# Modulation weights as plain fp32 blocks in four column groups, placed in the linear stages

## Chip, cores, metric

The kernel runs on one core of a Trainium2 chip. The metric is the device time of one execution in microseconds, the median of the runs shown. Engines are named as in the profile: PE (TensorE), PEld (its weight loads), DVE (VectorE), ACT (ScalarE), POOL (GpSimd), SP (SyncE, which only issues transfers here).

## The reference, cut

Two sequences of 256 tokens (latent `x`, context `ctx`), width 1024, pass through two layers with adaptive modulation (an mLSTM mixer, then latent attention, each with a convolutional feed-forward), and then through a second model that the change doesn't touch. What matters here is the modulation: for each layer, 6 parts of 1024 values from each of two conditions.

```python
def _modulation(cond, w, b):
    m = jax.nn.silu(cond) @ w + b
    return jnp.split(m[:, None, :], 6, axis=-1)
def _modulate(x, shift, scale):
    return x * (1 + scale) + shift
for i in range(DEPTH):       # DEPTH = 2
    ml = _modulation(c, ada_w[i], ada_b[i])   # six parts of 1024
    mc = _modulation(c_ctx[None, :], ada_w[i], ada_b[i])
    hl = _modulate(x, ml[0], ml[1])
    hc = _modulate(xc, mc[0], mc[1])
    ...                                                 # the mixer: mLSTM in layer 0
    x = _layer_norm(ALPHA * x + ml[2] * yl, ...)
    f = _conv_ffn(_modulate(x, ml[3], ml[4]), ...)
    x = _layer_norm(ALPHA * x + ml[5] * f, ...)
    ...                                                 # the same for the context
```

`ada_w` is 2 x 1024 x 6144 in fp32, 50 MB, and each weight serves only two vectors.

## The kernel before

**Weights as a stream.** All weight matrices come through one ring. SP loads blocks of 128 partitions by 1024 fp32 values (512 KB) into four raw slots (`sp_weights`, L352). ACT writes the upper part of a block in the fast fp32r format (`split_hi`, L340), DVE the remainder (`split_lo`, L349); both go into rings of four (`SPLIT`). A raw slot is free again when DVE has split it; a split slot when PE has used it (`w_used`). ACT runs three blocks ahead of PE (`AHEAD`): in the loop over chunks it splits up to block n+3 before it waits for chunk n's matmuls and copies its result out of PSUM. A product takes three fp32r matmuls per 128 inputs (upper x upper, upper x remainder, remainder x upper).

**Linear stages.** `pe_fm` (L371) computes 128 outputs x 512 tokens per chunk, with 8 x 128 inputs per weight block, lines 382 to 384; `pe_tm` (L423) computes 128 tokens x 256 outputs, four PSUM banks per chunk, lines 437 to 439. The first layer's mixer has the stages og (16 chunks, one block each), up (16, one each), v (`pe_tm`, 8 chunks of four blocks), qk (16 chunks of two blocks, with the gates' steps between), and the mixing itself (`pe_mlstm`, L1110): for each of four heads the scores, a weighing by DVE, ACT and POOL, sums, the squares of the head before, and the products with v.

**Banks.** PSUM has eight banks. `Banks` hands out seven in the order in which they were given back; the eighth (`ADA`) collects modulation. `pe_open` makes PE wait until the bank's last use has been emptied. In `pe_tm`, PE opens all four banks of a chunk before its first matmul; in `act_tm` ACT empties them (L707 in v) after the chunk's last matmul.

**Modulation.** `pe_ada(a)` makes 256 of 6144 columns for one layer: two blocks of 4 x 128 inputs by 256 columns, split like all weights, and eight matmuls per block (L554, L555) with a stationary tile in which columns 0 to 3 hold the two conditions' upper and lower parts. ACT copies four rows out (L568), PE turns them by two tiny transposes into the bank `ADA` (L540), and DVE adds the parts and the bias (L588 to L593) once a group of tiles is done. 48 such tiles: 8 before og, 8 in v and 16 in qk (one after each chunk), 4 at the entry of the mixing and 3 in each head, just ahead of its products with v:

```python
for h in range(4):
    ...
    pe_sums(e, h)
    if h:
        pe_head_squares(e, h - 1)
    for a in range(36 + 3 * h, 39 + 3 * h):
        pe_ada(e, a)
    ...
    pe_mix(e, h)
```

The order of each engine's work is written out by hand in this way; the engines run the same sequence of stages and meet at semaphores. SP's queue holds the weight loads in PE's order of use. POOL waits for the finished modulation (`mod_made`) before it modulates the context's half.

Of the kernel before, what the change touches and what calls it, by code (L numbers as in the profile page):

```python
# [14 lines left out]
P = 128  # L15
D = 1024
# [31 lines left out]
par_pe x_pe pads cond cond_hi cond_lo par_scaled wg_hi wg_lo  # L48
ada_turned mod_made mod_lat mod_ctx mod_hi mod_lo
# [75 lines left out]
class Weights:  # L125


    def __init__(self):
        self.blocks = []
        self.span = {}  # L130
        self.landed = []
        self.total = [0] * RAW
        self.hi = self.lo = 0

    def add(self, key, w, k0, nk, segs):
# [3 lines left out]
        self.total[n % RAW] += 16 * len(segs)  # L139
        self.landed.append(self.total[n % RAW])  # L140
        return n

# [53 lines left out]
def program(nc, I, out):  # L196
    with ExitStack() as ctx:
# [15 lines left out]
        emptied = [ctx.enter_context(nc.semaphore(f"emptied{i}")) for i in range(7)]  # L213
        pbank = [ctx.enter_context(nc.psum_tensor(f"bank{i}", [P, 512], F32)) for i in range(8)]
        ADA = pbank[7]
# [4 lines left out]
        bank, wts = Banks(7), Weights()  # L220
# [6 lines left out]
        ST = T(CONST + 4352, [P, 8, 2])  # L227
        STS = T(AUX, [P, 160], F32R)
        ROWS = [T(AUX + 640 + 1024 * i, [4, 256]) for i in range(2)]
# [101 lines left out]
        def split_hi(e, upto):  # L331

            while wts.hi < min(upto, len(wts.blocks)):
                n = wts.hi
                wts.hi += 1
                m = wts.size(n)
                e.wait_ge(raw_in[n % RAW], wts.landed[n])
                if n >= SPLIT:
                    e.wait_ge(s["w_used"], n - SPLIT + 1)
                e.activation(whi[n % SPLIT][:, 0:m], raw[n % RAW][:, 0:m], ACT.Copy).then_inc(s["w_hi"], 1)  # L340

        def split_lo(e, upto):

            while wts.lo < min(upto, len(wts.blocks)):
# [4 lines left out]
                e.tensor_tensor(wlo[n % SPLIT][:, 0:m], raw[n % RAW][:, 0:m], whi[n % SPLIT][:, 0:m].bitcast(F32),  # L349
                                ALU.subtract).then_inc(s["w_split"], 1)  # L350

        def sp_weights(e):  # L352
            for n, (w, k0, nk, segs) in enumerate(wts.blocks):
                if n >= RAW:
                    e.wait_ge(s["w_split"], n - RAW + 1)
                width = sum(c for _, c in segs)
                dst = raw[n % RAW][:, 0:nk * width].rearrange("p (k m) -> p k m", k=nk)
                o = 0
                for c0, c in segs:
                    e.dma_start(dst[:, :, o:o + c], w[k0 * P:(k0 + nk) * P, c0:c0 + c].rearrange("(k p) m -> p k m", p=P)  # L360
                                ).then_inc(raw_in[n % RAW], 16)
# [115 lines left out]
        def pool_loads(e):  # L477
            for i, seq in enumerate(("ctx", "ctx", "x", "x")):
                e.dma_start(XIN[:, i, :], I[seq][0, (i % 2) * P:(i % 2 + 1) * P, :]).then_inc(s["xin"], 16)
            e.memset(STS[:, 32:160].bitcast(F32), 0.0).then_inc(s["pads"], 1)  # L480
# [32 lines left out]

        sts = STS[:, 0:32].rearrange("p (k f) -> p k f", f=4)

        def act_cond(e):
# [4 lines left out]
            e.wait_ge(s["cond"], 1)  # L521
            e.activation(sts[:, :, 0:2], ST[:], ACT.Copy).then_inc(s["cond_hi"], 1)

        def dve_cond(e):
            e.wait_ge(s["cond_hi"], 1)
            e.tensor_tensor(sts[:, :, 2:4], ST[:], sts[:, :, 0:2].bitcast(F32), ALU.subtract).then_inc(s["cond_lo"], 1)

        turned = 0  # L530

        def pe_ada_turn(e):
            nonlocal turned
            l, m = divmod(turned, 24)
            r = ROWS[turned % 2]
            wait_emptied(e, ("ada", turned))
            turned += 1
            for q in range(2):
                o = 192 * l + 8 * m + 4 * q
                t = e.transpose(ADA[:, o:o + 4], r[:, q * P:q * P + P], ID[0:4, 0:4])  # L540
            t.then_inc(s["ada_turned"], 1)

        def pe_ada(e, a):
            l, m = divmod(a, 24)
            key = ("ada", a)
            ps = pe_open(e, key)
            if a == 0:
                e.wait_ge(s["cond_lo"], 1)
                e.wait_ge(s["pads"], 1)
            for k0 in (0, 4):  # L550
                wh, wl = pe_block(e, key, I["ada_w"][l], k0, 4, ((256 * m, 256),))
                for k in range(4):
                    lhsT = STS[:, 4 * (k0 + k):4 * (k0 + k) + P]
                    e.matmul(ps[:, 0:256], lhsT, wh[:, k, :], start=k0 + k == 0, stop=False, skip_group_check=True)  # L554
                    t = e.matmul(ps[:, 0:256], lhsT, wl[:, k, :], start=False, stop=k0 + k == 7, skip_group_check=True)  # L555
                t.then_inc(s["w_used"], 1)
            bank.give(key)
            if turned < a:
                pe_ada_turn(e)

        def act_ada(e, a):
            key = ("ada", a)
            for n in wts.span[key]:
                split_hi(e, n + 1 + AHEAD)
            e.wait_ge(s["w_used"], wts.end(key))
            if a >= 2:
                e.wait_ge(s["ada_turned"], a - 1)
            empties(e.activation(ROWS[a % 2][:], held(key)[0:4, 0:256], ACT.Copy), key)  # L568

        def dve_ada(e, a):  # L570
            for n in wts.span["ada", a]:
                split_lo(e, n + AHEAD)

        MADE = [(0, 0, 16, 1), (0, 16, 48, 4), (1, 0, 16, 1), (1, 16, 48, 4)]

        def pe_modulation(e, i):
            l, _, b, _ = MADE[i]
            while turned < 24 * l + b // 2:
                pe_ada_turn(e)

        def dve_modulation(e, i):
            l, a, b, part = MADE[i]
            e.wait_ge(s["ada_turned"], 24 * l + b // 2)
            v = ADA[:, 192 * l + 4 * a:192 * l + 4 * b].rearrange("p (m j) -> p m j", j=4)
            d = MOD[:, l, 2 * a:2 * b].rearrange("p (m j) -> p m j", j=2)
            c0 = col["ada_b"] + 48 * l
            bias = PAR[:, c0 + a:c0 + b].unsqueeze(2).broadcast_to([P, b - a, 2])
            dve_step(e.tensor_tensor(d, v[:, :, 2:4], bias, ALU.add))  # L588
            e.wait_ge(s["dve_step"], n_dve)
            dve_step(e.tensor_tensor(d, d, v[:, :, 0:2], ALU.add))  # L590
            e.wait_ge(s["dve_step"], n_dve)
            d = MOD[:, l, 16 * part:16 * part + 16]
            e.tensor_scalar(d, d, 1.0, None, ALU.add).then_inc(s["mod_made"], 1)  # L593
# [60 lines left out]
        def act_og(e):  # L654
# [4 lines left out]
            act_fm(e, "og", C16, evac)  # L659
# [9 lines left out]
        def act_up(e):  # L669
# [12 lines left out]
            act_fm(e, "up", C16, evac)  # L682
# [12 lines left out]
        def dve_up(e):  # L695
# [4 lines left out]
            dve_fm(e, "up", C16, evac)  # L700
# [133 lines left out]
        def act_qk(e):  # L834
# [12 lines left out]
            act_fm(e, "qk", C16, evac, after=lambda m: (next(gates, None), act_ada(e, 16 + m)))  # L847

        def dve_qk(e):
            gates = dve_gates(e)  # L850
            dve_fm(e, "qk", C16, None, after=lambda m: (next(gates, None), dve_ada(e, 16 + m)))

        def pe_qk(e):
            gates = pe_gates(e)
            pe_fm(e, "qk", I["m_w_qk"][0], 16, C16, lambda k: XCh[:, k, :], lambda k: XCl[:, k, :], TT,
                  ready=lambda k: e.wait_ge(s["xc_lo"], k + 1), after=lambda m: (next(gates, None), pe_ada(e, 16 + m)))
# [253 lines left out]
        def pe_mlstm(e):  # L1110
            for a in range(32, 36):
                pe_ada(e, a)
            pe_scores(e, 0)
            pe_weighed(0)
            for h in range(4):
# [5 lines left out]
                for a in range(36 + 3 * h, 39 + 3 * h):  # L1121
# [1431 lines left out]
```

## Time and profile before

| | us |
|---|---|
| median of 3 runs | 2328.15 (2327.82 to 2341.34) |
| the profiled execution, its own time | 2336.51 |
| its span, first to last instruction | 2334.8 |
| start, to the first og matmul | 0 to 60.8 |
| og and up | 60.8 to 241.4 |
| v | 241.4 to 444.8 |
| qk | 444.8 to 681.7 |
| mixing | 681.7 to 888 |

Times inside the profile count from the span's start. A PE row's duration includes the time that a matmul takes to pass the array, so consecutive matmuls overlap: their spacing is the distance of their starts. "Idle before" in brackets names what ended an engine's wait.

### The profile page before, as it was taken

How to read it: one execution, taken by the hardware profiler on the slowest of the kernel's cores; microseconds unless marked ns; L12 is line 12 of the kernel's file. 1: busy time of each engine (PE TensorE's matmuls, PEld its weight loads, DVE VectorE, ACT ScalarE, POOL GpSimd, SP SyncE). 2: the span in 40 equal slices, each digit the busy share in tenths (PEclk: the TensorE clock that was granted, in tenths of full speed). 3: DMA queues.
4: the chain of work that ended last, by engine and by line, in shares of the span. 5: the costliest groups of instructions: out<-in, count | busy, mean ns of one | idle time of the engine just before them, and what ended most of it. 6: DMA issues, size and time to landing. Idle time of an engine off the chain costs nothing.

```text
span 2334.8 us, 29193 instructions
## 1 busy us (share of the span) xinstructions
PE 2115.9 (91%) x11911; PEld 1773.7 (76%) x11911; DVE 1097.5 (47%) x1698; ACT 916.1 (39%) x1501; POOL 184.3 (8%) x259
## 2 busy tenths in 40 slices
PE   5999999999998889989999978898999758899989
PEld 5788999878875657768888856567999757588757
DVE  4435332424345763254443234345664595434553
ACT  4334232433342442253332234345553424533553
POOL 4200000000001000010000000000000294000000
PEclk8999999999999989989999988798999888678867
DMA  8443343335562332223333221303656523133201
GB/s 236 140 121 95 114 127 127 113 105 171 154 189 90 99 101 76 69 73 99 100 91 98 82 68 38 94 28 109 182 173 181 154 78 94 51 77 98 78 17 37
DMA packets 397221, 246.63 MB, mean 106 GB/s; under 512 B 28199, under 2 KB 393237, under 8 KB 397088
## 3 DMA queue, kind: packets, MB, share of 16 engines
q1 hardware_dynamic: 390672, 228.46, 33.6%
q0 software_dynamic: 6096, 16.11, 2.0%
q8 instruction: 95, 1.56, 0.3%
q10 hardware_dynamic: 320, 0.20, 0.0%
q14 instruction: 38, 0.31, 0.0%
HBM read 239.46 MB, written 5.24 MB: 105 GB/s over the span
## 4 chain that ended last, share of the span: by engine, by line
PE 81%; DVE 10%; ACT 4%; DMA 3%; issue 2%; POOL 0%; SPq 0%; DVEq 0%; ACTq 0%; POOLq 0%
PE bank L382 17%; PE bank L383 17%; PE bank L384 17%; PE bank L437 4%; PE bank L438 3%; PE bank L439 3%; PE bank L872 3%; DVE t L1801 2%; DVE t L349 2%; DMA t<-in_ada_w 2%; PE bank L1066 1%; PE bank L1948 1%; PE bank L554 1%; PE bank L555 1%; PE bank L948 1%
## 5 line engine op out<-in xcount | busy, mean ns | idle before, releaser
L382 PE MATMUL bank<-t,t 128*128 128x512 f32 (+1 forms) x2308 | 820.7, 356 | 49.1 <-DVE t L605 24.9
L383 PE MATMUL bank<-t,t 128*128 128x512 f32 (+1 forms) x2308 | 801.1, 347 | 0.0
L384 PE MATMUL bank<-t,t 128*128 128x512 f32 (+1 forms) x2308 | 800.4, 347 | 0.0
L349 DVE TENSOR_TENSOR t<-t,t 128x1024 fp32r<-128x1024 f32 (+3 forms) x454 | 526.5, 1178 | 536.8 <-ACT t L340 536.5
L340 ACT ACTIVATE t<-t 128x1024 fp32r<-128x1024 f32 (+3 forms) x454 | 458.5, 1017 | 580.6 <-PE bank L384 390.3
L382 PEld LDWEIGHTS bank<-t,t 128*128 128x128 f32 x2308 | 453.3, 196 | 121.6 <-issue 56.2
L383 PEld LDWEIGHTS bank<-t,t 128*128 128x128 f32 x2308 | 454.9, 197 | 49.6 <-issue 2.9
L384 PEld LDWEIGHTS bank<-t,t 128*128 128x128 f32 x2308 | 455.0, 197 | 49.0
L437 PE MATMUL bank<-t,t 128*128 128x256 f32 (+1 forms) x672 | 197.2, 294 | 13.1 <-DVE t L349 7.5
L438 PE MATMUL bank<-t,t 128*128 128x256 f32 (+1 forms) x672 | 195.2, 290 | 0.0
L439 PE MATMUL bank<-t,t 128*128 128x256 f32 (+1 forms) x672 | 194.9, 290 | 0.0
L437 PEld LDWEIGHTS bank<-t,t 128*128 128x128 f32 x672 | 134.1, 200 | 16.0 <-issue 7.7
L438 PEld LDWEIGHTS bank<-t,t 128*128 128x128 f32 x672 | 134.3, 200 | 0.0
L439 PEld LDWEIGHTS bank<-t,t 128*128 128x128 f32 x672 | 134.2, 200 | 0.0
L554 PE MATMUL bank<-t,t 128*128 128x256 f32 x384 | 106.0, 309 | 16.4 <-DVE t L349 16.0
L555 PE MATMUL bank<-t,t 128*128 128x256 f32 x384 | 102.6, 300 | 0.0
L872 PE MATMUL bank<-t,t 128*8 128x128 f32 x428 | 67.0, 328 | 33.1 <-ACT t L879 31.0
L554 PEld LDWEIGHTS bank<-t,t 128*128 128x128 f32 x384 | 79.5, 207 | 21.0 <-issue 12.0
L1202 DVE SCALAR_TENSOR_TENSOR t<-bank,t,t 128x256 f32<-128x256 f32 x48 | 21.7, 481 | 153.3 <-PE bank L384 153.3
L872 PEld LDWEIGHTS bank<-t,t 128*8 128x8 f32 x428 | 44.1, 106 | 55.2 <-issue 33.9
L1323 ACT ACTIVATE t<-bank 128x256 f32<-128x256 f32 (+1 forms) x66 | 27.4, 415 | 136.4 <-PE bank L384 136.4
L555 PEld LDWEIGHTS bank<-t,t 128*128 128x128 f32 x384 | 79.8, 208 | 0.5
(309 smaller groups left out, 1977.6 us busy)
## 6 DMA issues: line engine op xcount, KB each, us to landing
t<-in_ada_w SPq DMA_DIRECT2D x96, 512.0 KB, 5.0
t<-in_ffn_w_in SPq DMA_DIRECT2D x88, 512.0 KB, 3.8
t<-in_m_w_v SPq DMA_DIRECT2D x32, 512.0 KB, 3.4
t<-in_m_w_qk SPq DMA_DIRECT2D x32, 512.0 KB, 4.0
t<-in_ffn_w_out SPq DMA_DIRECT2D x32, 512.0 KB, 3.6
t<-in_e_w_in SPq DMA_DIRECT2D x28, 512.0 KB, 3.7
t<-in_o_w_in SPq DMA_DIRECT2D x18, 512.0 KB, 3.8
t<-in_m_w_og SPq DMA_DIRECT2D x16, 512.0 KB, 4.3
```

The costliest lines, as they stand in the source:

```text
L340: e.activation(whi[n % SPLIT][:, 0:m], raw[n % RAW][:, 0:m], ACT.Copy).then_inc(s["w_hi"], 1)
L349: e.tensor_tensor(wlo[n % SPLIT][:, 0:m], raw[n % RAW][:, 0:m], whi[n % SPLIT][:, 0:m].bitcast(F32), ALU.subtract).then_inc(s["w_split"], 1)
L382: e.matmul(o, wh[:, k, :], hi(kk), start=kk == 0, stop=False, skip_group_check=True)
L383: e.matmul(o, wh[:, k, :], lo(kk), start=False, stop=False, skip_group_check=True)
L384: t = e.matmul(o, wl[:, k, :], hi(kk), start=False, stop=kk == K - 1, skip_group_check=True)
L437: e.matmul(os[j], hi(kk)[:, c], wh[:, k, :], start=kk == 0, stop=False, skip_group_check=True)
L438: e.matmul(os[j], lo(kk)[:, c], wh[:, k, :], start=False, stop=False, skip_group_check=True)
L439: t = e.matmul(os[j], hi(kk)[:, c], wl[:, k, :], start=False, stop=z, skip_group_check=True)
L554: e.matmul(ps[:, 0:256], lhsT, wh[:, k, :], start=k0 + k == 0, stop=False, skip_group_check=True)
L555: t = e.matmul(ps[:, 0:256], lhsT, wl[:, k, :], start=False, stop=k0 + k == 7, skip_group_check=True)
L872: t = e.matmul(ps[0:8, 0:P], ECOL[:, 7 - i:15 - i], q[:, i * P:i * P + P], start=c + i == 0, stop=c == n - 1 and i == nb - 1, skip_group_c ...
L1801: t = e.scalar_tensor_tensor(out=CY[:, c, :], in0=CIN[:, c, k:k + TC], scalar=pc("a_conv_w_2", 4 * k + c), in1=CY[:, c, :], op0=ALU.mult, ...
```

## The change

The modulation weights are no longer split. They are loaded as blocks of 128 inputs by 1024 columns, one whole part in eight blocks (12 parts, 96 blocks of 512 KB as before), through the same ring of raw slots; such a slot is free again when PE has used it. Four plain fp32 matmuls of 256 columns per block write to partitions 0, 32, 64 and 96 of one bank, with a stationary tile of 32 columns of which two hold the conditions. After eight blocks ACT copies 128 x 256 values, PE transposes them in two steps into a bank, and DVE adds the bias. The bank of a part stays open over its eight blocks. The blocks are called from hooks after the chunks: 16 before og, one after each chunk of og and up, three after each of v, one and two in turn in qk, none in the mixing. `Banks` hands out all eight banks.

```diff
-        ADA = pbank[7]
-        bank, wts = Banks(7), Weights()
+        bank, wts = Banks(8), Weights()
...
+    def add_plain(self, w, k0, segs):
+        n = len(self.plain)
+        self.plain.append((w, k0, 1, segs))
+        return self.load((False, n), segs)
...
         def sp_weights(e):
-            for n, (w, k0, nk, segs) in enumerate(wts.blocks):
-                if n >= RAW:
-                    e.wait_ge(s["w_split"], n - RAW + 1)
+            for i, (split, n) in enumerate(wts.stream):
+                w, k0, nk, segs = (wts.blocks if split else wts.plain)[n]
+                if i >= RAW:
+                    before, m = wts.stream[i - RAW]
+                    if before:
+                        e.wait_ge(s["w_split"], m + 1)
+                    else:
+                        e.wait_ge(s["ada_used"], m + 1)
...
+        HOOKS = [1] * 32 + [3] * 8 + [1, 2] * 8 + [0] * 3
+        ada_at = [16 + sum(HOOKS[:h]) for h in range(len(HOOKS) + 1)]
+
+        def parts_done(h):
+
+            return [] if h < 0 else [i // 8 for i in range(ada_at[h], ada_at[h + 1]) if i % 8 == 7]
+
+        def pe_ada(e, i):
+            part, k = divmod(i, 8)
+            l, p = divmod(part, 6)
+            slot, landed = wts.add_plain(I["ada_w"][l], k, ((D * p, D),))
+            if i == 0:
+                e.wait_ge(s["cond"], 1)
+                e.wait_ge(s["pads"], 1)
+            ps = pe_open(e, ("rows", part)) if k == 0 else held(("rows", part))
+            e.wait_ge(raw_in[slot], landed)
+            for q in range(4):
+                t = e.matmul(ps[32 * q:32 * q + 32, 0:256], ST[:, k, :],
+                             raw[slot][:, 256 * q:256 * q + 256], start=k == 0, stop=k == 7, skip_group_check=True)
+            t.then_inc(s["ada_used"], 1)
+            if k == 7:
+                bank.give(("rows", part))
+
+        def act_ada_rows(e, part):
+            e.wait_ge(s["ada_used"], 8 * part + 8)
+            if part:
+                e.wait_ge(s["ada_turned"], part)
+            empties(e.activation(ROWS[:], held(("rows", part))[:, 0:256], ACT.Copy), ("rows", part))
+
+        def pe_ada_turn(e, part):
+            ps = pe_open(e, ("ada", part))
+            wait_emptied(e, ("rows", part))
+            for f in range(2):
+                t = e.transpose(ps[:, f * P:f * P + P], ROWS[:, f * P:f * P + P], ID)
             t.then_inc(s["ada_turned"], 1)
+            bank.give(("ada", part))
...
+        def pe_hook(e, h):
+            for part in parts_done(h - 2):
+                pe_ada_turn(e, part)
+            for i in range(ada_at[h], ada_at[h + 1]):
+                pe_ada(e, i)
+
+        def act_hook(e, h):
+            for part in parts_done(h - 1):
+                act_ada_rows(e, part)
+
+        def dve_hook(e, h):
+            for part in parts_done(h - 3):
+                dve_modulation(e, part)
...
-            act_tm(e, "v", CV, 4, evac, after=lambda m: act_ada(e, 8 + m))
+            act_tm(e, "v", CV, 4, evac, after=lambda m: act_hook(e, 32 + m))
...
         def pe_mlstm(e):
-            for a in range(32, 36):
-                pe_ada(e, a)
+            for h in range(56, 59):
+                pe_hook(e, h)
...
-                for a in range(36 + 3 * h, 39 + 3 * h):
-                    pe_ada(e, a)
...
-            for a in range(8):
-                pe_ada(e, a)
-            pe_modulation(e, 0)
+            for i in range(16):
+                pe_ada(e, i)
+                if i == 11:
+                    pe_ada_turn(e, 0)
+            pe_ada_turn(e, 1)
...
-            pe_tm(e, "v", I["m_w_v"][0], 16, CV, lambda k: XMh[:, k, :], lambda k: XMl[:, k, :], 4, after=lambda m: pe_ada(e, 8 + m))
+            pe_tm(e, "v", I["m_w_v"][0], 16, CV, lambda k: XMh[:, k, :], lambda k: XMl[:, k, :], 4, after=lambda m: pe_hook(e, 32 + m))
```

`Weights` keeps the order of both kinds of blocks in `stream`. The other edits of the diff pass the hooks to og, up and qk in the same way on PE, ACT and DVE, and renumber the waits on `mod_made`, which now counts parts.

## Rows read from the trace of the kernel before

**Rows 1.** The page, part 1: busy time, share, instructions of PE.

```profile
PE 2115.9 (91%) x11911; PEld 1773.7 (76%) x11911; DVE 1097.5 (47%) x1698; ACT 916.1 (39%) x1501; POOL 184.3 (8%) x259
```

**Rows 2.** Stretches by stage: length, busy us (instructions) per engine, granted clock, DMA.

```profile
core 0: us, PE busy (x) PEld busy (x) DVE busy (x) ACT busy (x) POOL busy (x), PEclk, DMA share, GB/s
...
60.80:241.40 180.60, 176.93 (x769) 145.25 (x770) 79.93 (x100) 75.05 (x105) 13.62 (x21) 0.99 0.39 117
241.40:444.80 203.40, 203.40 (x1677) 202.35 (x1677) 56.05 (x47) 58.59 (x87) 0.00 (x0) 0.99 0.39 122
444.80:681.70 236.90, 229.15 (x1116) 191.59 (x1115) 96.00 (x97) 94.39 (x125) 4.99 (x10) 0.97 0.47 142
681.70:888.00 206.30, 174.81 (x930) 124.80 (x930) 134.45 (x185) 83.00 (x128) 19.07 (x40) 0.91 0.33 105
```

**Rows 3.** PE's timeline after head 0's squares: start, us, instruction.

```profile
763.00 0.39 PE L554 MATMUL bank<-t,t 128*128 128x256 f32 x1
763.22 0.28 PE L555 MATMUL bank<-t,t 128*128 128x256 f32 x1
763.34 0.28 PE L554 MATMUL bank<-t,t 128*128 128x256 f32 x1
```

**Rows 4.** PE's timeline in qk: a modulation tile's begin and end, gate wait.

```profile
485.87 0.28 PE L554 MATMUL bank<-t,t 128*128 128x256 f32 x1
...
488.08 0.50 PE L382 MATMUL bank<-t,t 128*128 128x512 f32 x1
...
507.67 0.77 PE L382 MATMUL bank<-t,t 128*128 128x512 f32 x1 [5.04 <-DVE t L349]
```

**Rows 5.** The chain of waits: start, us, piece (plain fp32 matmuls).

```profile
1518.81 1.73 PE bank L1462 x8
...
2186.14 1.91 PE bank L2249 x32
```

**Rows 6.** PE's timeline at the start: token transposes, last modulation, og's second chunk.

```profile
14.24 6.62 PE L505 MATMUL bank<-t,t 128*128 128x128 f32 x32 [3.96 <-DMA t<-in_x]
...
54.20 0.34 PE L540 MATMUL bank<-t,t 4*128 4x4 f32 x2
...
68.84 0.40 PE L382 MATMUL bank<-t,t 128*128 128x512 f32 x1
```

**Rows 7.** A load at the start (chain); loads of m_w_v (by tile).

```profile
25.18 6.36 DMA t<-in_ada_w
...
DMA to landing us min/median/max: 3.2/3.4/5.5
```

**Rows 8.** PE's timeline from the last chunk of up into v.

```profile
237.03 0.39 PE L383 MATMUL bank<-t,t 128*128 128x512 f32 x1
237.26 0.39 PE L384 MATMUL bank<-t,t 128*128 128x512 f32 x1
241.24 0.39 PE L437 MATMUL bank<-t,t 128*128 128x256 f32 x1 [3.59 <-DVE t L692]
```

**Rows 9.** Timelines of PE and ACT at a chunk's end in v.

```profile
265.87 0.28 PE L554 MATMUL bank<-t,t 128*128 128x256 f32 x1
...
266.07 1.21 ACT L707 ACTIVATE t<-bank 128x256 f32<-128x256 f32 x4 [4.64 <-PE bank L439]
```

**Rows 10.** PE's wait ahead of qk, and the stretch behind it.

```profile
447.78 0.77 PE L382 MATMUL bank<-t,t 128*128 128x512 f32 x1 [2.71 <-DVE t L722]
...
448.00:452.00 4.00, 4.00 (x10) 3.13 (x11) 4.00 (x8) 4.00 (x9) 0.00 (x0) 0.50 0.41 121
```

**Rows 11.** Timelines of PE and DVE in the mixing: entry, heads 0 and 1.

```profile
694.34 0.70 PE L940 MATMUL bank<-t,t 32*128 32x512 f32 x2
...
721.19 1.76 DVE L1057 TENSOR_TENSOR t<-t,t 128x1536 f32<-128x1536 f32 x1
...
729.31 2.85 PE L1066 MATMUL bank<-t,t 128*128 128x512 f32 x8
733.46 8.01 PE L1066 MATMUL bank<-t,t 128*128 128x512 f32 x24 [1.30 <-ACT t L568]
...
772.15 2.85 PE L1066 MATMUL bank<-t,t 128*128 128x512 f32 x8
```

More of the change, by code:

```diff
@@ L128, in __init__, with load @@
     def __init__(self):
-        self.blocks = []
+        self.blocks, self.plain, self.stream = [], [], []
+        self.slot, self.landed = [], []
         self.span = {}
-        self.landed = []
         self.total = [0] * RAW
         self.hi = self.lo = 0
+    def load(self, entry, segs):
+        i = len(self.stream) % RAW
+        self.stream.append(entry)
+        self.total[i] += 16 * len(segs)
+        return i, self.total[i]
     def add(self, key, w, k0, nk, segs):
@@ L138, in add @@
         self.span.setdefault(key, []).append(n)
-        self.total[n % RAW] += 16 * len(segs)
-        self.landed.append(self.total[n % RAW])
-        return n
+        slot, landed = self.load((True, n), segs)
+        self.slot.append(slot)
+        self.landed.append(landed)
+        return n
+    def add_plain(self, w, k0, segs):
+        n = len(self.plain)
+        self.plain.append((w, k0, 1, segs))
+        return self.load((False, n), segs)
     def size(self, n):
@@ L226, in program @@
         MOD = T(CONST + 3584, [P, 2, 96])
-        ST = T(CONST + 4352, [P, 8, 2])
-        STS = T(AUX, [P, 160], F32R)
-        ROWS = [T(AUX + 640 + 1024 * i, [4, 256]) for i in range(2)]
+        ST = T(AUX, [P, 8, 32])
+        ROWS = T(AUX + 1024, [P, 256])
         WG = T(A3 + 16384, [P, 24, 16])
@@ L336, in split_hi @@
                 m = wts.size(n)
-                e.wait_ge(raw_in[n % RAW], wts.landed[n])
+                e.wait_ge(raw_in[wts.slot[n]], wts.landed[n])
                 if n >= SPLIT:
                     e.wait_ge(s["w_used"], n - SPLIT + 1)
-                e.activation(whi[n % SPLIT][:, 0:m], raw[n % RAW][:, 0:m], ACT.Copy).then_inc(s["w_hi"], 1)
+                e.activation(whi[n % SPLIT][:, 0:m], raw[wts.slot[n]][:, 0:m], ACT.Copy).then_inc(s["w_hi"], 1)
         def split_lo(e, upto):
@@ L543, in pe_ada @@
[L543 to L574, printed above, removed]
@@ new lines, in dve_modulation @@
+        def dve_modulation(e, part):
+            l, p = divmod(part, 6)
+            e.wait_ge(s["ada_turned"], part + 1)
+            v = held(("ada", part))[:, 0:256].rearrange("p (f q r) -> p q f r", f=2, q=4)[:, :, :, 0:2]
+            d = MOD[:, l, 16 * p:16 * p + 16]
+            c0 = col["ada_b"] + 48 * l + 8 * p
+            bias = PAR[:, c0:c0 + 8].rearrange("p (q f) -> p q f", f=2).unsqueeze(3).broadcast_to([P, 4, 2, 2])
+            t = e.tensor_tensor(d.rearrange("p (q f r) -> p q f r", q=4, f=2), v, bias, ALU.add)
+            empties(t, ("ada", part))
+            wait_emptied(e, ("ada", part))
+            if p in (1, 4):
+                e.tensor_scalar(d, d, 1.0, None, ALU.add).then_inc(s["mod_made"], 1)
+            else:
+                e.tensor_copy(d, d).then_inc(s["mod_made"], 1)
@@ L1137, in act_mlstm @@
         def act_mlstm(e):
-            for a in range(32, 36):
-                act_ada(e, a)
+            for h in range(56, 59):
+                act_hook(e, h)
             act_weigh(e, 0)
@@ L1144, in act_mlstm @@
                     act_head_squares(e, h - 1)
-                for a in range(36 + 3 * h, 39 + 3 * h):
-                    act_ada(e, a)
                 if h < 3:
@@ L1154, in dve_mlstm @@
         def dve_mlstm(e):
-            for a in range(32, 36):
-                dve_ada(e, a)
+            for h in range(56, 59):
+                dve_hook(e, h)
             dve_weigh(e, 0)
@@ L1161, in dve_mlstm @@
                     dve_root(e, h - 1, 512)
-                for a in range(36 + 3 * h, 39 + 3 * h):
-                    dve_ada(e, a)
                 if h < 3:
@@ L1566, in act_first @@
             act_cond(e)
-            for a in range(8):
-                act_ada(e, a)
+            act_ada_rows(e, 0)
+            act_ada_rows(e, 1)
             act_modulate(e, 0, TT, Hh, tmpA3, ("og", 0))
```

94 lines of the change are left out of this document (28 added, 66 removed).

## The prediction

> **What bounds the kernel now.** I read the busy times first, then the stages as stretches of time, then PE's timeline at their edges, the chain of waits last. TensorE (PE) is busy 91% of the span [rows 1]. By stage [rows 2]: from og to qk, PE works nearly without a gap (176.9 of 180.6, 203.4 of 203.4, 229.2 of 236.9 us), with ACT and DVE under half busy; there every PE instruction added or removed counts in full. In the mixing, PE has 174.8 of 206.3 us, DVE 134.5. There the modulation tiles stand between the steps of a head, and each waits for load, ACT's upper split and DVE's lower one. What is saved there is a chain, not only matmuls.
>
> The change leaves 96 loads of 512 KB. It takes away 96 splits on ACT and 96 on DVE (off the path in the linear stages, on it in the mixing), and replaces 8 fast matmuls per block by 4 plain fp32 ones. 32 blocks leave the mixing, 32 enter og and up; v goes from 16 to 24, qk from 32 to 24, 16 stay at the start.
>
> **Price of a block on PE, and of its hook.** Before: 8 matmuls at a spacing of 0.12 us (763.22 to 763.34 [rows 3]), 0.95 us. Two blocks with the small turn take 2.2 us from the end of a chunk to the next [rows 4]. After: the trace has no plain fp32 matmuls into neighbouring column groups. Upper end: plain fp32 matmuls of 256 columns come as 8 instructions for 4 matmuls in 1.73 us [rows 5]; one after the other, a block costs 1.73. Lower end: 16 tiny fp32 matmuls (32 instructions) take 1.91 us [rows 5], 0.12 each however small; four cannot go below 0.48. Between them: each matmul is two instructions that add into the same partitions, so these two follow one another, but the second one of a group and the first of the next group share no output. If these overlap pairwise, a block costs half of 1.73, 0.87. I take 0.87, though the row nearest in shape is the serial one: groups on separate partitions have no reason to wait for each other, and the pair of instructions has one. Both ends are rivals below.
>
> The page "TensorEngine Tiling (Array Packing)" of the Trainium skill (Key Properties) says that different column tiles run independently, which alone would give about 0.43, below my floor. "TensorE: Matmul & The Clock Gate" (Part 3, The mechanism) says that matmuls start strictly in program order; with two instructions per matmul that gives the 0.87. No run here shows either.
>
> Each hook also changes the shape used on PE. After 8-column matmuls, the first wide one kept PE 0.22 us instead of 0.12 [rows 3], so 0.1 each way, 0.2 per hook (0 if it is hidden). A turn of a finished part is two transposes; 32 took 6.62 us [rows 6], so 0.4.
>
> **Start.** PE begins modulation at 20.9 us and ends at 54.2 [rows 6]. After: four blocks are there, and three more rounds of the four-slot ring cost a load (6.36 us [rows 7]) plus a block of 0.87, so it ends near 43, 11 us earlier. Given back: before, ACT and DVE split the first og blocks ahead; now they do it inside modulating, where ACT waits for og's third block, which is only issued after DVE has split the first. I estimate og's first chunk to end 20.8 us after the last modulation block, against 14.6 before (68.84 minus 54.2 [rows 6]). Net -5 us.
>
> **og and up.** 32 hooks of 0.87 + 0.2, four turns of 0.4: +36. SP's queue changes here: the split block of chunk m+3 is queued behind a plain block that waits until PE has used plain block m. Load 5.5, ACT 1.1, ACT's copies out of the bank 1.2, DVE 2, DVE split 1.2: 11 us, against two chunks of 24 x 0.227 [rows 8] plus hooks, 13 us. It is covered, by 2 us. At the end of up the same order makes ACT late with the last chunk, and PE, which already waits 3.59 us there [rows 8], waits some 3 more.
>
> **v.** Here a new wait appears. A chunk takes four PSUM banks of eight, one is held by the open modulation part, so three are free and the next chunk needs at least one bank of the chunk just ended. ACT empties that bank, but in ACT's order the upper splits of the next chunk's first three blocks come before. Of these, the second and third lie in ring slots that PE frees only when it uses plain blocks 1 and 2, after the chunk's last matmul (T). Before, splits freed every slot, and the copies started 0.2 us after T [rows 9]. After, with m_w_v's loads between 3.2 and 5.5 us [rows 7]: second block issued at T+1.1, landed T+5.1, split T+6.2; third issued T+2, landed T+6.4, split T+7.5; one or two copies of 0.3 us [rows 9], and the next chunk starts at T+7.9 instead of T+2.2. That is +5.7, with PE idle for 5. Behind idling comes the lower clock: after 2.71 us of waiting, the granted clock was 0.50 for 4 us [rows 10] (1.2 GHz), 2 us lost. Seven boundaries x 7.7 = +54. The last boundary, to qk, has a third block behind plain block 3, then 1.2 us of copies: matmuls begin at T+10.7 instead of T+5, +6.
>
> **qk.** 16 hooks of 2.2 go (-35.2), 24 x 0.87 + 16 x 0.2 + three turns come (+25.3). PE's wait of 5.04 us at the gate steps [rows 4] shrinks by perhaps 1.5. Net -11.5. Banks aren't short here (one per chunk), so late copies cost nothing until the end.
>
> **Mixing.** Entry: four tiles, from 681.7 [rows 2] to PE's first base matmul at 694.34 [rows 11], go: 12.6. In their place ACT still splits the third block of the next projection before it copies the last key chunk and the last part's rows: 6 us. Net -6.6. Head 0: mixing could start when DVE's sum ends (721.19 + 1.76 = 722.95) and started at 729.31, then lost 1.3 to a bank held by modulation [rows 11]: -7.7. In the other three heads, PE's tiles stood alone from the squares' end to the mix (first at 763.00 [rows 3]), 9.2, 10.1 and 10.1 us, and 1.3 and 1.4 of bank wait: -32. What is late next is DVE's weighing, which starts 10 us earlier as well, so the gain holds. Together -46.
>
> **Sum.** -5 + 36 + 3 + 54 + 6 - 11.5 - 46 = +36 us on the profiled execution (2336.51; span 2334.8). That lies 8 us above the median of 2328.15, against which I forecast 2364. POOL's queue keeps its work; it starts with the parts it waits for. Behind the mixing only the eighth bank differs; I cost that at 0, at best -3.
>
> **Rivals.**
> Serial groups (the change then doesn't do what its four groups say): 1.73 per block. Start +2, og and up 32 x 1.93 + 1.6 = +63, entry of v +3, v +62 (stalls shorter, hooks longer), its end +8, qk +9, mixing -47: +100, 2428. For it: the nearest row. Against: a stationary tile of 32 columns per group.
> Full overlap: 0.48. Start -5, og and up +23, +3, v +50, +4.5, qk -21, mixing -46: +8, 2336. Against it: the pairs of instructions.
> No late copies in v (the faster side): ACT reaches its first copy within some 2.8 us of T, so the hook hides it. Then the stalls of v, its edges and the clock losses go: -20 at 0.87 (2306), -53 at 0.48 (2275); I take 2290. For it: ACT has over half its time free, and loads take 3.2 at best. Against: even such a load plus a split is over 4 us after the block that frees its slot. It decides there: under 2.8 us it wins, above it each us costs 7.
>
> **How the numbers follow.** Forecast 0.36, no late copies 0.26, serial 0.19, full overlap 0.19. The forecast's own range: landing 3.2 to 5.5 (10 us either way), clock loss 0 to 14, shape change 0 to 11: 2330 to 2385. For 8 in 10 I go to the middle of the outer cases, 2282 to 2430. About 1% (23 us) is what a measurement here tells from no change. Faster takes three quarters of the third rival and the short-load end of full overlap: 0.25. Within 1%: the rest of both and the low end of the forecast: 0.25. Slower: 0.50.
>
> **What would show it.** Spacing of the plain matmuls: 0.22 us per group is the forecast, 0.43 serial, 0.12 full. In v, PE should show seven gaps of about 5 us put down to ACT's copies, and before each of them ACT waiting for an m_w_v load; without them the third rival holds. The mixing should be 46 us shorter, og and up 36 us longer. If the mixing shrinks by less than 30, or og shows PE waiting for splits, the steps on them are wrong.

## The result, and the profile after the change

The changed kernel takes 2366.9 us (median of four runs, 2365.2 to 2370.2), the kernel before 2332.6 beside it: ratio 1.0137, 95% interval 1.0114 to 1.016. It is slower by 1.4%; the forecast was 2364.0. The profiled execution took 2366.18 us, 29.7 more than the one of before, and so did its span.

Page of the changed kernel: busy times (against [rows 1]), and of the groups of the costliest instructions the one that holds the plain matmuls.

```profile
PE 2088.1 (88%) x11839; PEld 1699.2 (72%) x11839; DVE 986.7 (42%) x1613; ACT 812.2 (34%) x1368; POOL 185.8 (8%) x259
...
L560 PE MATMUL bank<-t,t 128*32 128x256 f32 x768 | 61.2, 419 | 11.0 <-DMA t<-in_ada_w 11.0
```

Every engine on the path does less than before, PE too: 27.8 us less. The kernel is slower all the same, so the loss is idle time and a lower clock. The stretches by stage say where (columns as in [rows 2]): modulation at the start; og and up; v with its end; qk; the mixing.

```profile
20.70:52.77 32.07, 16.52 (x137) 4.79 (x137) 5.24 (x12) 3.86 (x6) 12.01 (x18) 0.59 0.83 267
52.77:279.53 226.76, 209.74 (x1030) 152.36 (x1031) 80.99 (x106) 76.48 (x109) 12.76 (x20) 0.95 0.57 170
279.53:550.43 270.90, 215.40 (x1734) 207.87 (x1735) 40.44 (x38) 45.16 (x72) 0.00 (x0) 0.88 0.34 111
550.43:757.28 206.85, 205.06 (x1012) 159.29 (x1016) 59.69 (x71) 55.96 (x74) 4.98 (x10) 0.99 0.46 133
757.28:915.91 158.63, 133.01 (x642) 85.49 (x642) 91.29 (x146) 44.01 (x75) 19.55 (x40) 0.87 0.13 40
```

v with its end is 67 us longer than its row of before (which stops 3 us short of qk's first matmul), with PE idle for 55 of 270.9 us where it had no gap, and a granted clock of 0.88 for 0.99. Behind the gaps PE's granted clock is low: 0.50 to 0.65 in the first 4 us after each of the seven, here after the second, 0.50 (1.2 GHz).

```profile
345.90:349.90 4.00, 3.97 (x18) 4.00 (x19) 1.62 (x2) 1.18 (x2) 0.00 (x0) 0.50 0.78 266
```

og and up are longer by 46, and PE is idle there for 17. qk and the mixing are shorter.

PE's timeline of the changed kernel shows the plain matmuls (L560) at the start and between two chunks of og, a turn (L576) in og, chunk ends in v, and qk's first matmul.

```profile
20.70 1.93 PE L560 MATMUL bank<-t,t 128*32 128x256 f32 x32
...
71.46 0.39 PE L402 MATMUL bank<-t,t 128*128 128x512 f32 x1
71.78 0.64 PE L560 MATMUL bank<-t,t 128*32 128x256 f32 x8
72.34 0.50 PE L400 MATMUL bank<-t,t 128*128 128x512 f32 x1
...
78.02 0.64 PE L560 MATMUL bank<-t,t 128*32 128x256 f32 x8
...
123.97 0.41 PE L576 MATMUL bank<-t,t 128*128 128x128 f32 x2 [2.21 <-ACT t L570]
...
305.43 1.50 PE L560 MATMUL bank<-t,t 128*32 128x256 f32 x24
...
313.60 0.55 PE L455 MATMUL bank<-t,t 128*128 128x256 f32 x1 [6.66 <-ACT t L570]
...
371.15 1.50 PE L560 MATMUL bank<-t,t 128*32 128x256 f32 x24
...
378.65 0.55 PE L455 MATMUL bank<-t,t 128*128 128x256 f32 x1 [6.00 <-ACT t L721]
...
550.43 0.77 PE L400 MATMUL bank<-t,t 128*128 128x512 f32 x1 [10.29 <-DVE t L736]
```

Three readings. A block costs PE 0.48 us: four blocks, 32 instructions, in 1.93. A hook of one block costs 0.80: the period of og's chunks is 78.02 - 71.78 = 6.24, against 5.44 of matmuls alone (24 at 0.227). And PE stands idle for 6 to 7 us at the end of each inner chunk of v, seven times, until ACT has made its copies. What ACT does there, and which loads the queue SP has issued by then:

```profile
309.48 1.06 ACT L353 ACTIVATE t<-t 128x1024 fp32r<-128x1024 f32 x1 [20.10 <-DMA t<-in_m_w_v]
...
310.96 1.06 ACT L353 ACTIVATE t<-t 128x1024 fp32r<-128x1024 f32 x1 [0.42 <-DMA t<-in_m_w_v]
311.93 1.19 ACT L721 ACTIVATE t<-bank 128x256 f32<-128x256 f32 x4
312.98 0.41 ACT L570 ACTIVATE t<-bank 128x256 f32<-128x256 f32 x1
...
306.13 1.48 SPq L378 DMA_DIRECT2D t<-in_m_w_v  x3
307.66 0.50 SPq L378 DMA_DIRECT2D t<-in_ada_w  x1
```

The chunk's matmuls end at 305.43. SP can issue the next m_w_v loads only now (306.13), as the plain blocks ahead of them in the ring are being used. ACT, idle for 20.1 us in front of its split, does two splits when they land, and only then the copies that PE waits for. The waits of the whole kernel (who waits for what: us in all, times, longest) confirm it:

```profile
ACT t L353 <- DMA t<-in_m_w_v: 165.6, 23, 20.3
...
PE bank L455 <- ACT t L721: 25.1, 4, 6.9
...
PE bank L455 <- ACT t L570: 20.1, 3, 6.8
PE bank L576 <- ACT t L570: 15.7, 5, 6.0
```

The last of these rows is one that the prediction had at the mixing's entry alone: PE's turns wait for ACT's rows copy too, 2.2 to 3.6 us in og and up and 6.0 at the mixing's entry.

### The profile page after: what moved, and what is told of

It is laid out like the page before. It is cut to its first block, busy times and chain, and to the rows that moved or that the text cites. A ratio compares the mean times of both kernels' runs of the same rounds, so it can differ in the third digit from the quotient of the medians.

```text
span 2364.5 us, 28676 instructions
## 1 busy us (share of the span) xinstructions
PE 2088.1 (88%) x11839; PEld 1699.2 (72%) x11839; DVE 986.7 (42%) x1613; ACT 812.2 (34%) x1368; POOL 185.8 (8%) x259
## 4 chain that ended last, share of the span: by engine, by line
PE 80%; DVE 8%; DMA 5%; ACT 4%; issue 2%; SPq 0%; POOL 0%; ACTq 0%; DVEq 0%; POOLq 0%
PE bank L400 17%; PE bank L401 16%; PE bank L402 16%; PE bank L455 4%; PE bank L456 4%; PE bank L457 4%; PE bank L886 3%; DVE t L1806 2%; PE bank L560 2%; DMA t<-in_m_w_v 2%; PE bank L1080 1%; PE bank L1953 1%; PE bank L962 1%; DVE t L362 1%; PE bank L2154 1%
## 5 line engine op out<-in xcount | busy, mean ns | idle before, releaser
L362 DVE TENSOR_TENSOR t<-t,t 128x1024 fp32r<-128x1024 f32 (+3 forms) x358 | 414.7, 1167 | 629.7 <-ACT t L353 629.3
L353 ACT ACTIVATE t<-t 128x1024 fp32r<-128x1024 f32 (+3 forms) x358 | 360.4, 1007 | 878.2 <-PE bank L402 328.3
L400 PEld LDWEIGHTS bank<-t,t 128*128 128x128 f32 x2308 | 453.4, 196 | 148.3 <-issue 80.8
L402 PEld LDWEIGHTS bank<-t,t 128*128 128x128 f32 x2308 | 455.2, 197 | 50.0
L401 PEld LDWEIGHTS bank<-t,t 128*128 128x128 f32 x2308 | 455.4, 197 | 49.1 <-issue 2.9
L455 PE MATMUL bank<-t,t 128*128 128x256 f32 (+1 forms) x672 | 204.8, 305 | 57.8 <-ACT t L721 25.1
L456 PE MATMUL bank<-t,t 128*128 128x256 f32 (+1 forms) x672 | 202.4, 301 | 0.0
L457 PE MATMUL bank<-t,t 128*128 128x256 f32 (+1 forms) x672 | 201.7, 300 | 0.0
L455 PEld LDWEIGHTS bank<-t,t 128*128 128x128 f32 x672 | 141.9, 211 | 63.2 <-issue 53.6
L456 PEld LDWEIGHTS bank<-t,t 128*128 128x128 f32 x672 | 141.9, 211 | 0.0
L457 PEld LDWEIGHTS bank<-t,t 128*128 128x128 f32 x672 | 141.6, 211 | 0.0
L560 PE MATMUL bank<-t,t 128*32 128x256 f32 x768 | 61.2, 419 | 11.0 <-DMA t<-in_ada_w 11.0
L703 DVE SCALAR_TENSOR_TENSOR t<-bank,t,t 128x510 f32<-128x510 f32 (+1 forms) x60 | 39.0, 649 | 70.0 <-ACT t L1288 70.0
L1288 ACT ACTIVATE t<-bank,t 128x512 f32<-128x512 f32 (+1 forms) x44 | 29.6, 672 | 93.4 <-PE bank L402 93.4
L1806 DVE SCALAR_TENSOR_TENSOR t<-t,t,t 128x256 f32<-128x256 f32 x76 | 49.5, 653 | 2.3
```

The lines of the kernel that those rows point to most:

```text
L353: e.activation(whi[n % SPLIT][:, 0:m], raw[wts.slot[n]][:, 0:m], ACT.Copy).then_inc(s["w_hi"], 1)
L362: e.tensor_tensor(wlo[n % SPLIT][:, 0:m], raw[wts.slot[n]][:, 0:m], whi[n % SPLIT][:, 0:m].bitcast(F32), ALU.subtract).then_inc(s["w_split ...
L400: e.matmul(o, wh[:, k, :], hi(kk), start=kk == 0, stop=False, skip_group_check=True)
L401: e.matmul(o, wh[:, k, :], lo(kk), start=False, stop=False, skip_group_check=True)
L402: t = e.matmul(o, wl[:, k, :], hi(kk), start=False, stop=kk == K - 1, skip_group_check=True)
L455: e.matmul(os[j], hi(kk)[:, c], wh[:, k, :], start=kk == 0, stop=False, skip_group_check=True)
```

## The experiments

The theory after the result: ACT's order, splits three blocks ahead before the copies of the chunk that has ended, together with loads that lie behind plain blocks in the ring, makes the loss; the block itself is cheap because four column groups work at once. The rivals: the late loads bind whatever ACT's order is; the cheap block comes from its narrow stationary; the move, not the waits, costs the time.

**1. In v, ACT copies first.** The first experiment alters only the order of ACT's instructions in v.

```diff
 def act_tm(...):
     for n in wts.span[st, m]:
-        split_hi(e, n + 1 + AHEAD)
+        split_hi(e, min(n + 1 + AHEAD, wts.end((st, m)) + 1))
...
     if after:
         after(m)
+    split_hi(e, wts.end((st, m)) + AHEAD)
```

> The changed kernel at 2366.9 us, with one thing altered: in v, ACT splits no further than the first block of the next chunk before it copies the finished chunk out and makes the rows copy; the splits of the two blocks behind it come after the copies. Theory (order on ACT: PE's gap of 5.7 to 6.8 us at each of v's seven inner chunk ends is ACT standing before the split of a block whose load is late, with the copies queued behind it): the seven gaps shrink to under 1 us and the half clock behind each goes, -42 - 15, so about 2312 us, and PE's waits for ACT L721 and L570 in v are gone. Rival (the late loads themselves bound: in the ring they lie behind three plain blocks that PE frees only at the chunk's end): the wait turns up a block later as PE waiting for the split of the second or third block of the next chunk, 3 to 5 us each, and the time stays within 2340 to 2367.

Measured: 2320.5 us, ratio to before 0.9944 (0.9925 to 0.9964), so 46 us under the changed kernel. Five of the seven gaps are gone, and the time is 8 us over the theory's 2312 and well under the rival's 2340. Two gaps stayed. PE's and DVE's timelines of this run at the first of them:

```profile
354.97 1.50 PE L562 MATMUL bank<-t,t 128*32 128x256 f32 x24
361.85 0.55 PE L455 MATMUL bank<-t,t 128*128 128x256 f32 x1 [5.38 <-issue]
...
360.43 1.23 DVE L362 TENSOR_TENSOR t<-t,t 128x1024 fp32r<-128x1024 f32 x1 [12.25 <-ACT t L353]
361.58 0.17 DVE L589 TENSOR_TENSOR t<-bank,t 128x16 f32<-128x16 f32 x1
```

The profile names no releaser ("issue"), but PE goes on 0.1 us after DVE's modulation step (L589, 361.58 + 0.17), which stands behind a lower split that waits for a late load by way of ACT. A turn's bank is emptied by that step. It looks like the same fault on a second engine; run 6 tries that.

**2. Copies first everywhere.** The same order on ACT in og, up and qk, and at v's end.

```diff
 def act_fm(...):
     for n in wts.span[st, m]:
-        split_hi(e, n + 1 + AHEAD)
+        split_hi(e, n + AHEAD if n + 1 == wts.end((st, m)) else n + 1 + AHEAD)
...
     if after:
         after(m)
+    if m < len(chunks) - 1:
+        split_hi(e, wts.end((st, m)) + AHEAD)
...
 # xc on ACT, and in the same way with split_lo on DVE
     for m in range(16):
+        if m == 8:
+            split_hi(e, wts.end(("v", 7)) + 2)
```

> As the first experiment, and the same order on ACT in og, up and qk as well, and at v's end (the copies of the last chunk first, and the splits of qk's first blocks put among the sixteen conversions of xc on ACT and DVE). Theory (the same late rows copy holds PE's turns in og and up, three times 5 us, and v's end behind the splits holds qk's first matmul, 5 to 8 us): a further -15 - 6, about 2290 us. Rival (ACT's splits three ahead are what keeps PE fed where loads are late, and taking them later starves it in og and up, where a chunk lasts only 5.4 us): og and up grow by some tenths of a us a chunk, and the time is 2310 or more, no better than the first experiment.

Measured: 2277.9 us, ratio 0.9759 (0.9732 to 0.9786), 12 us below what the theory gave. The stretches of this run, from og and up to the mixing:

```profile
52.46:263.18 210.72, 204.80 (x1030) 149.82 (x1030) 82.43 (x105) 75.67 (x108) 12.81 (x20) 0.97 0.62 180
263.18:477.45 214.27, 201.95 (x1735) 194.50 (x1735) 39.23 (x37) 45.20 (x71) 0.00 (x0) 0.97 0.40 131
477.45:680.66 203.21, 202.96 (x1012) 157.54 (x1016) 60.91 (x72) 60.18 (x76) 5.00 (x10) 1.00 0.53 148
680.66:827.35 146.69, 126.45 (x644) 81.13 (x643) 91.30 (x146) 43.18 (x74) 19.58 (x40) 0.91 0.14 44
```

og and up are 16.0 us shorter than in the changed kernel, 14.1 of them ahead of up's last matmul: the turns there wait for nothing more, so their three waits cost nearly 5 us each with the lower clock behind them. The rival, splits taken too late, is out: og and up show no such wait behind the first chunk. v's end gains 8 us, where the sum had 6. The mixing is 8 us shorter than in run 1 (154.9 there), where its turn still waited 6.05 us for the rows copy; that had not been in the sum.

**3. One column group.** The loads, counts and waits of the changed kernel, with all four matmuls of a block in the same 32 rows.

```diff
-    t = e.matmul(ps[32 * q:32 * q + 32, 0:256], ST[:, k, :],
+    t = e.matmul(ps[0:32, 0:256], ST[:, k, :],
```

> All four matmuls of a plain block write the same 32 rows, so one column group serves all; loads, counts and waits stay as they are. Left out: three quarters of the modulation values are not made in their own rows, and the four parts of the inputs' columns overwrite one another. Theory (the block's 0.48 us comes from four column groups working at the same time): the block goes back to four times 0.43, about 1.73 us, the 96 blocks cost 1.25 us more each, 2470 to 2490 us. Rival (a stationary of 32 columns is quick by itself, in whatever group): the block stays near 0.5 us and the time within 10 us of 2367. Half way (each matmul's two instructions overlap, groups don't): 0.9 us a block, about 2405 us.

Measured: 2453.7 us, ratio 1.0513 (1.0482 to 1.0545), 87 us over the changed kernel where the theory said 103 to 123. The price of a block is as it said: in og the blocks of this run lie 7.50 us apart, against 6.24, so 1.74 us each.

```profile
76.02 1.91 PE L560 MATMUL bank<-t,t 128*32 128x256 f32 x8
...
83.52 1.91 PE L560 MATMUL bank<-t,t 128*32 128x256 f32 x8
```

Not all 96 blocks pay it: at the start the blocks wait for their loads anyway (og begins 3.6 us later, not 20), and in v the longer blocks lie partly beside ACT's late copies. The narrow stationary alone gives nothing; the half-way price, 0.9, which had been the forecast's, is shown for neither form.

**4. The new form at the places of before.**

```diff
-HOOKS = [1] * 32 + [3] * 8 + [1, 2] * 8 + [0] * 3
+HOOKS = [0] * 32 + [2] * 8 + [2] * 16 + [8] * 4 + [0]
...
 # pe_mlstm, and in the same way act_mlstm and dve_mlstm
-    for h in range(56, 59):
-        pe_hook(e, h)
+    pe_hook(e, 56)
...
     if h:
         pe_head_squares(e, h - 1)
+    pe_hook(e, 57 + h)
```

Beside this, rows copies, turns and modulation steps follow a hook sooner in the mixing, and the splits ahead stop at qk's end.

> The new form at about the places of the kernel before: no plain block in og and up, two after each chunk of v and of qk, eight at the entry of the mixing and eight in each of heads 0 to 2; so that m_w_out's first blocks are not loaded behind them, the splits three ahead stop at qk's end and are made up before the mixing's last head. Theory (the move, not the form, costs og and up their 40 us and saves the mixing's 44): og and up return to within 3 us of before, the mixing's stage is 175 to 190 us (32 blocks of 0.48 us and their turns, where before had 203 and the change 159), v stays near the change's, about 2345 us. Rival (the mixing is set by what it waits for at its entry and from DVE, so cheap blocks hide in its holes): the mixing stays near 160 us and the time is about 2325, under both kernels. Other rival (in the mixing 16 MB of loads set the pace, as they fall among its own work): the mixing is over 200 us again and the time about 2370.

Measured: 2347.8 us, ratio 1.0059 (1.0041 to 1.0078). The total is the theory's, two of its terms are not: the mixing took 196.4 us, not 175 to 190 (nearer to the other rival's 200, with loads that set the pace), and v with its end 254.0, 17 less than in the changed kernel, with two blocks behind a chunk in place of three. og and up were back within 1 us of before. The stretch of the mixing:

```profile
701.71:898.13 196.42, 161.31 (x906) 93.77 (x907) 96.92 (x157) 45.79 (x81) 19.21 (x40) 0.83 0.36 121
```

The last four of one head's eight blocks in it, in PE's timeline:

```profile
837.56 0.90 PE L560 MATMUL bank<-t,t 128*32 128x256 f32 x8 [2.77 <-DMA t<-in_ada_w]
838.82 1.08 PE L560 MATMUL bank<-t,t 128*32 128x256 f32 x8 [0.36 <-DMA t<-in_ada_w]
840.09 1.08 PE L560 MATMUL bank<-t,t 128*32 128x256 f32 x8 [0.19 <-DMA t<-in_ada_w]
841.39 1.08 PE L560 MATMUL bank<-t,t 128*32 128x256 f32 x8 [0.22 <-DMA t<-in_ada_w]
```

And PE's waits for these loads in the whole run, where the changed kernel has 11.0 us in 11:

```profile
PE bank L560 <- DMA t<-in_ada_w: 29.4, 27, 4.5
```

Of eight blocks in a row, four are in the ring, and each of the others comes when its 512 KB have landed, 1.28 us apart, at half the clock (granted 0.53 from 837.5 to 842.3). So the new form alone takes 6 us from the mixing (196.4 against the 202.4 from qk's last matmul to the next projection's first in the kernel before; the splits made up there are in it), and the move takes the other 38: a chunk of og or up gives each load 6 us of cover, while in the mixing only the four blocks that the ring holds come covered.

**5. Plain blocks spread over v's chunks**, ACT's order as in the changed kernel: one behind each of a chunk's first three weight blocks.

```diff
 def pe_tm(..., between=None):
     for k0, nk in kblocks(K, 4):
...
+        if between:
+            between(m, k0 // 4)
...
+def pe_between(m, b):
+    if b < 3:
+        pe_ada(e, ada_at[32 + m] + b, give=False)
```

> The changed kernel at 2366.9 us with the order on ACT left as it is, and in v one plain block behind each of a chunk's first three weight blocks in place of three behind the fourth. Theory (ACT is late because the loads of the blocks it must split before it copies lie in the ring behind plain blocks that PE frees only at the chunk's end): now the ring is free in time, the gaps behind ACT L721 and L570 fall under 1.5 us, -57, and two more changes of shape a chunk cost +5, about 2315 us. Rival (a split three blocks ahead is late whatever lies before it in the ring): the gaps stay at 4 us or more and the time at 2350 or above.

Measured: 2342.9 us, ratio 1.0027 (1.0007 to 1.0048). It lies between the two. The waits of this run:

```profile
ACT t L353 <- DMA t<-in_m_w_v: 198.6, 32, 14.4
...
PE bank L455 <- ACT t L723: 13.2, 4, 3.8
PE bank L455 <- ACT t L572: 11.1, 3, 4.0
```

The seven gaps fell from 45.2 us in all to 24.3, and none went. v's end became 8 us shorter and its entry 5 us longer. At the first gap (PE's third plain block, SP's next loads, ACT's last split and its copies):

```profile
307.63 0.64 PE L562 MATMUL bank<-t,t 128*32 128x256 f32 x8
...
308.33 0.37 SPq L378 DMA_DIRECT2D t<-in_m_w_v  x1
...
309.29 0.43 SPq L378 DMA_DIRECT2D t<-in_m_w_v  x1
...
315.03 1.06 ACT L353 ACTIVATE t<-t 128x1024 fp32r<-128x1024 f32 x1 [1.99 <-DMA t<-in_m_w_v]
315.99 1.19 ACT L723 ACTIVATE t<-bank 128x256 f32<-128x256 f32 x4
```

The next chunk's loads still go out only when the third plain block has been used, and that is late for copies that stand behind their splits. So the plain blocks at a chunk's end make about 3 of the 6.5 us of a gap. The rest stays with blocks inside the chunk, and this run doesn't part order from ring for it: the kernel before had the same order, a ring that only splits freed, and its copies 0.2 us after the chunk [rows 9]. The loss takes both, the order and a ring in which loads wait for plain blocks. Changing the order is enough to end it: five gaps in run 1, the other two in run 6.

**6. The order on DVE too**, on top of the second experiment.

```diff
 def dve_tm(...):
     for n in wts.span[st, m]:
-        split_lo(e, n + AHEAD)
+        split_lo(e, min(n + AHEAD, wts.end((st, m)) + 1))
...
     if after:
         after(m)
+    if m < len(chunks) - 1:
+        split_lo(e, wts.end((st, m)) + AHEAD - 1)
```

> The second experiment (2277.9 us) with the same order on DVE in v: its modulation step first, then the subtractions for the blocks two and three ahead. In the second experiment two gaps of 5.3 and 5.1 us are left, 343.04 and 424.50 us, in which the profile names no releaser. Theory (PE can't open the next chunk's bank, as it held a turn's values and DVE empties it only behind a subtraction that waits for ACT's late split): both gaps go, with about 2 us of half clock behind each, -14, about 2264 us. Rival (the bank waits for something else): no change, 2278 us.

Measured: 2265.6 us, ratio 0.9697 (0.9677 to 0.9717); the theory said 2264. v's stretch with its end is now

```profile
261.99:463.45 201.46, 198.34 (x1734) 190.78 (x1735) 39.26 (x37) 45.21 (x71) 0.00 (x0) 1.00 0.43 139
```

against 270.9 in the changed kernel and 203.4 in [rows 2] (which stops 3 us short of qk's first matmul), at the full clock throughout, though it holds half as many modulation blocks again as before.

**7. Pairs of blocks in og and up**, on top of run 6.

```diff
-HOOKS = [1] * 32 + [3] * 8 + [1, 2] * 8 + [0] * 3
+HOOKS = [0, 2] * 16 + [3] * 8 + [1, 2] * 8 + [0] * 3
```

> The kernel of the run before it in this list, with the 32 plain blocks of og and up in pairs behind every second chunk in place of one behind each. Theory (of the 0.80 us of a hook 0.48 are the block and 0.32 the change of shape on PE, paid once a hook): 16 changes fewer, -5, about 2259 us if that run comes to 2264. Rival A (the 0.32 us belongs to the block): no change. Rival B (two plain blocks side by side in the ring of four leave the next chunk's weight block late): a chunk behind a pair waits for its split, 1 us or more each, +10 or more.

Measured: 2261.0 us (2256.8 to 2264.5), ratio 0.9678 (0.9656 to 0.9699). The intervals of this run and the one before overlap, so the 4.6 us between the medians alone would not carry it; PE's timeline in og does (last wide matmul before a pair, the pair, the first wide one after):

```profile
71.65 0.39 PE L402 MATMUL bank<-t,t 128*128 128x512 f32 x1
71.97 1.07 PE L566 MATMUL bank<-t,t 128*32 128x256 f32 x16
...
72.97 0.50 PE L400 MATMUL bank<-t,t 128*128 128x512 f32 x1
```

From wide to wide it takes 1.32 us with two blocks and 0.88 with one (72.34 - 71.46 above), so the second block costs 0.44 and the first 0.65 more than the usual 0.23, and the wide matmuls after it start some 0.1 late. No gap came of the pairs. The page "TensorEngine Tiling (Array Packing)" of the Trainium skill (Key Properties) says that changing the tiling mode drains TensorE; the trace agrees in that the price falls on the change and not on the block, about 0.3 us a hook. No run here parts a drain from other costs of the change.

**8. One group, two places.** As run 3, with neighbouring matmuls writing different columns of the bank.

```diff
-    t = e.matmul(ps[32 * q:32 * q + 32, 0:256], ST[:, k, :],
+    t = e.matmul(ps[0:32, 256 * (q % 2):256 * (q % 2) + 256], ST[:, k, :],
```

> As the third experiment (one group of 32 rows for all four matmuls), but the first and third matmul of a block write columns 0 to 255 of the bank and the second and fourth columns 256 to 511, so that neighbours never add to the same values. Left out: three quarters of the modulation values are not made in their own rows, and parts of the inputs' columns overwrite one another. Theory (it is the column group that lets the four work at once): a block stays at about 1.75 us and the time near 2450 us. Rival (matmuls that add to the same place wait for one another, and four groups help only because they write four places): a block falls to 0.9 us and the time to about 2405 us.

Measured: 2456.9 us in one run (before: 2329.4 beside it). PE's timeline in og:

```profile
77.67 1.91 PE L560 MATMUL bank<-t,t 128*32 128x256 f32 x8
85.18 1.91 PE L560 MATMUL bank<-t,t 128*32 128x256 f32 x8
```

Period 7.51 us, as in run 3. It is the column group that lets the matmuls overlap, not the place that they add to.

## Why the prediction was right, and where it was not

The total was right by 3 us, and the mechanism that decided it was the forecast one. Terms were wrong in opposite directions, though, so part of the agreement is luck: the steps of the forecast add up to 36.5 us, and the two profiled executions from which the steps are measured lie 29.7 apart. A step ends at a stage's last matmul or at the next one's first; "og and up" counts from og's second chunk, so it is shorter than the stretch shown above.

| Step | forecast | measured |
|---|---|---|
| start, to og's second chunk | -5 | -3.3 |
| og and up | +36 | +39.6 |
| entry of v | +3 | +2.0 |
| v | +54 | +57.3 |
| v to qk | +6 | +7.1 |
| qk | -11.5 | -25.1 |
| mixing | -46 | -43.9 |
| behind the mixing | 0 | -3.9 |

**v: the right chain and the right sum.** The forecast let the next chunk start at T + 7.9; the seven lie at T + 7.5 to 8.8 (mean 8.05). Between the chunks of before lay 2.2 us (once 1.9). That makes 41 us more, and the seven chunks behind the gaps are 2.1 us longer each, 14.7 in all, for the forecast 2.0 of lower clock; the other 1.3 are the first chunk's, behind v's entry. Two small errors inside the 7.9 cancel. The third block's split ended at T + 6.6 to 6.7 five times (7.1 and 8.0 the other two), not 7.5: ACT's second row above gives 310.96 + 1.06 - 305.43 = 6.6. And PE went on behind the third of ACT's copies (four gaps) or behind the rows copy (three), 0.8 to 1.6 us after the split, where the forecast had one or two copies of 0.3. Cheaper blocks free their slots a little sooner (SP issues the second block's load at T + 0.7, not T + 1.1), but the next chunk still waits for ACT, so PE idles longer, 6.5 us for the forecast 5. Runs 1, 2 and 6 show the cause by taking it away: v with its end returns to 201.5 us. The rival of no late copies, given 0.26, is what run 6 makes of the kernel, by changing that order. Its price at 0.48 a block was 53 us under the kernel before (2275), and run 6 lies 70 under (2265.6 against 2335.9 beside it); the turns' waits in og, up and the mixing, which run 2 ends, were not in it. At 0.87 a block the prediction gives that rival -20 and 2306 us; -20 makes it 2308.

**The price of a block: wrong.** "If these overlap pairwise, a block costs half of 1.73, 0.87." It costs 0.48, the lower end, which was the rival of full overlap at 0.19. The two instructions of one matmul do not hold the other groups up; that matmuls start one after the other doesn't either, as the starts lie only 0.06 us apart. The spacing named as the sign for it, 0.12 us per group, is the one seen (1.93 us for 16 groups). The reason given for a middle price was argued and not read from any row; both ends were. It shows in qk: 24 blocks at 0.39 less are 9.4 of the 13.6 us by which qk came out better, and PE's wait at the gate steps, which shrank from 5.04 to 1.78 us and not by 1.5, is another 1.8; the last 2.4 were not followed up.

**og and up: right sum, wrong terms.** 31 hooks of 0.80 make 24.8, where the forecast had 1.07 each. The other 14.8 us are three turns for which PE waits for ACT's rows copy (2.21, 3.31 and 3.63 us), and the lower clock behind them (granted 0.57 to 0.62 in the 4 us after each). The step said "It is covered, by 2 us", of PE's wait for splits; that held. It did not ask who else queues behind ACT's late split: the turn does. Run 2 takes these waits away, and og and up become shorter by 14 us up to up's last matmul.

**The mixing: right**, with one wait that was not seen in full: the forecast had 6 us of entry for the late rows copy, the trace has 6.0 ahead of the turn, and run 2 shows that 8 us of the stage hang on it.

**Start and rest.** The modulation at the start ended at 46.7 us, not near 43, and og's first chunk 18.8 us later, not 20.8; the two partly cancel. The part behind the mixing takes 1453 us in the kernel before, 1449 in the changed one, and 1445 to 1451 in the runs, none of which alters it. So the 3.9 us there may be chance, and are not shown to come from the eighth bank.

The rival of full overlap had the right price of a block, and its own sum gave +8 us. It is short of the 29.7 by 16.6 in og and up, where the turns' waits were missing, and by 7.3 in v.

## What to carry to other kernels

When a load is put into a ring ahead of others, look at each engine's own order for what stands behind the instruction that waits for it: copies that free a bank should come before a prefetch that may stall. Here that order was worth 101 us of 2367 (89 by run 2, on ACT and, at v's end, on DVE as well; 12 by run 6, on DVE in v), and turned a change that lost 1.4% into one that gains 3.0% (3.2% in pairs). Move loads to where matmuls cover them, and cost an unseen operation by the ends that rows show rather than by a middle that only an argument gives.

## What was not expected of the hardware

Plain fp32 matmuls with a stationary of 32 columns, in four column groups, start 0.06 us apart (32 instructions in 1.93 us), against 0.22 in one group (1.74 for eight), so all four groups run at the same time even though each matmul is two instructions. Loads of 512 KB that PE uses as they come land 1.28 us apart in run 4, about 410 GB/s, so in the mixing a block that the ring doesn't hold yet costs its load and not its matmuls. Behind each of v's gaps of 6 to 7 us PE lost another 2.1 us, with a granted clock of 0.50 in the 4 us shown, in a stage that has 0.88 in the mean and 1.00 without the gaps.
